# An eleventh 2 MB weight buffer for the third down matrix, in a block of token mixers and 32 experts

## The diff under test

It does three things. The reservation for dynamic transfers, at the start of SBUF, shrinks from 16 KB to 1 KB of each partition. An eleventh 16 KB buffer, `spare`, is set up, and the third down matrix (j = 2) always goes there, as one transfer of 2 MB, behind the first two. With that the buffer of the first up matrix is no longer shared with a down matrix, so its load for the next team is issued together with those of the third and the fourth; only the fourth down matrix is still loaded in quarters into the buffer of the second up matrix.

```diff
@@ -198,6 +198,7 @@
         oRT_slot = nc.alloc_sbuf_tensor_at("oRT_slot", [P, 4096], F32, offset=oRT_at)
+        spare = sb("spare", [P, 4096])
@@ -233,8 +234,8 @@
-        down01_loaded = sem("down01_loaded")
-        down23_loaded = [sem(f"down23_loaded{f}") for f in range(FT)]
+        down012_loaded = sem("down012_loaded")
+        down3_loaded = [sem(f"down3_loaded{f}") for f in range(FT)]
@@ -310,9 +311,10 @@
-        slots = [ring[:, s, :] for s in range(6)] + [oRT_slot[:, :], mid[:, :], store[:, :], hT_slot[:, :]]
-
-        G_AT, U_AT, D_AT = (3, 4, 5, 6), (7, 0, 1, 2), (8, 9, 7, 0)
+        slots = [ring[:, s, :] for s in range(6)] + [oRT_slot[:, :], mid[:, :], store[:, :], hT_slot[:, :],
+                                                         spare[:, :]]
+
+        G_AT, U_AT, D_AT = (3, 4, 5, 6), (7, 0, 1, 2), (8, 9, 10, 0)
@@ -421,17 +423,16 @@
                 load_halves(0, wu_v, U_AT, (2, 3), up_loaded, h)
-            for j in range(2):
+            for j in range(3):
                 load_down(0, j)
...
-            def load_last_two(p, n):
+            def load_last(p, n):
 
                 for f in range(FT):
                     sp.wait_ge(up_half if f < FT // 2 else up_done, n + 1)
-                    for j in (2, 3):
-                        load_down(p, j, f)
+                    load_down(p, 3, f)
@@ -443,15 +444,15 @@
                     load_halves(q, wg_v, G_AT, range(TEAM), gate_loaded, h)
-                load_last_two(p, n)
+                load_last(p, n)
                 for h in range(2):
-                    load_halves(q, wu_v, U_AT, (2, 3), up_loaded, h)
+                    load_halves(q, wu_v, U_AT, (0, 2, 3), up_loaded, h)
                 for h in range(2):
                     sp.wait_ge(down_done[1] if h else down_half, n + 1)
-                    load_halves(q, wu_v, U_AT, (0, 1), up_loaded, h)
-                for j in range(2):
+                    load_halves(q, wu_v, U_AT, (1,), up_loaded, h)
+                for j in range(3):
                     load_down(q, j)
-            load_last_two(NP - 1, passes - 1)
+            load_last(NP - 1, passes - 1)
@@ -1246,9 +1247,9 @@
-                    pe.wait_ge(down01_loaded, 32 * n + 32)
+                    pe.wait_ge(down012_loaded, 48 * n + 48)
                     for f in range(FT):
-                        pe.wait_ge(down23_loaded[f], 32 * n + 32)
+                        pe.wait_ge(down3_loaded[f], 16 * n + 16)
@@ -1276,7 +1277,7 @@
-    nc = _bacc.Bacc("TRN2", target_bir_lowering=False, num_devices=1)
+    nc = _bacc.Bacc("TRN2", target_bir_lowering=False, num_devices=1, dynamic_dma_scratch_size=1024)
```

More of the change, by code:

```diff
@@ L409, in load_down @@
                 dst = slots[D_AT[j]][:, words].rearrange("p (c n) -> p c n", n=D)
-                sp.dma_start(dst, src[:, steps, :]).then_inc(down01_loaded if f is None else down23_loaded[f], 16)
+                sp.dma_start(dst, src[:, steps, :]).then_inc(down012_loaded if f is None else down3_loaded[f], 16)
             sp.wait_ge(chunk_used, CH * (Q_WRET + 2))
```

## The computation

```python
proj = rms_norm(x, g_mix) @ w_in                  # attention q, k, v; retention q, k, v, g; gates
...
x = x + merged @ w_out
h2 = rms_norm(x, g_ffn).reshape(B * S, D)
# hier_moe: the best of 4 groups, then the best 2 of its 8 experts, weighted by gate
y = jnp.zeros((N, D_MODEL), jnp.float32)
for grp in range(N_EXPERT_GROUPS):
    a = jnp.einsum('nd,edf->enf', h, wg[grp])     # w_gate: 32 x 1024 x 512
    u = jnp.einsum('nd,edf->enf', h, wu[grp])     # w_up:   32 x 1024 x 512
    hid = jax.nn.silu(a) * u * gate[:, grp].T[:, :, None]
    y = y + jnp.einsum('enf,efd->nd', hid, wd[grp])   # w_down: 32 x 512 x 1024
x = rms_norm(x + y, g_final)
```

## The kernel as it stood

| | us |
|---|---|
| median of 3 runs | 828.68 (828.01 to 828.89) |
| the profiled execution, its own time | 828.76 |
| its span in the profile | 827.0 |
| PE busy | 598.7 (72%) |
| DVE busy | 247.8 (30%) |
| ACT busy | 216.6 (26%) |
| main transfer queue | 255.36 MB, 81.9% of 16 engines' span |

### One profiled run, no edit

The page is one execution under the profiler, slowest core; times in us unless marked ns, Lnnn a source line. Parts: engine busy times, 40 slices in busy tenths (PEclk is TensorE's granted clock), DMA queues, the critical chain, the costliest instruction groups (busy, mean ns, idle before and its releaser), DMA issues.

```text
span 827.0 us, 12110 instructions
## 1 busy us (share of the span) xinstructions
PE 598.7 (72%) x4486; PEld 426.1 (52%) x4487; DVE 247.8 (30%) x427; ACT 216.6 (26%) x306; POOL 11.2 (1%) x25
## 2 busy tenths in 40 slices
PE   3999999999999999749391490590690680870966
PEld 3999999999999998643140140230320320320321
DVE  6676584756664457340000000000000000000001
ACT  4454544566545434210020010010110200200201
POOL 2000000000000000000000000000000000000000
PEclk9999999999999999859796696695695795895898
DMA  6545526478786557966999999999999999999994
GB/s 207 162 110 140 165 82 180 134 240 247 241 265 188 190 181 257 358 249 257 415 419 419 416 418 421 414 417 421 416 414 423 416 415 420 418 416 418 419 412 171
DMA packets 109348, 255.79 MB, mean 309 GB/s; under 512 B 7952, under 2 KB 69520, under 8 KB 93712
## 3 DMA queue, kind: packets, MB, share of 16 engines
q1 hardware_dynamic: 109040, 255.36, 81.9%
q10 hardware_dynamic: 288, 0.17, 0.1%
HBM read 254.45 MB, written 1.05 MB: 309 GB/s over the span
## 4 chain that ended last, share of the span: by engine, by line
PE 56%; DMA 20%; SPq 17%; issue 3%; DVE 3%; ACT 1%; DVEq 0%; ACTq 0%
PE ps L989 55%; DMA ring<-in_w_down 19%; SPq L401 10%; SPq L410 7%; DMA gain<-in_g_mix 1%; ACT work L561 1%; DVE hn L690 1%; DVE hn L865 0%; ACT work L626 0%; PE ps L1068 0%; PE ps L1092 0%; DVE hn L983 0%; PE ps L1002 0%; DVE hT L698 0%; DVE split L666 0%
## 5 line engine op out<-in xcount | busy, mean ns | idle before, releaser
L989 PE MATMUL ps<-store,work 128*32 128x512 f32 x128 | 73.9, 733 | 183.0 <-DMA ring<-in_w_down 183.0
L989 PE MATMUL ps<-ring,work 128*32 128x512 f32 x896 | 187.0, 613 | 1.0
L666 DVE TENSOR_TENSOR split<-ring,split 128x768 fp32r<-128x768 f32 (+2 forms) x132 | 120.6, 933 | 92.1 <-ACT split L515 91.6
L989 PE MATMUL ps<-hT,split 128*128 128x256 f32 x1152 | 142.2, 286 | 1.8 <-DVE hT L698 1.8
L989 PEld LDWEIGHTS ps<-hT,split 128*128 128x128 f32 x1152 | 140.6, 194 | 2.9 <-issue 2.3
L515 ACT ACTIVATE split<-ring 128x768 fp32r<-128x768 f32 (+2 forms) x132 | 107.4, 825 | 119.5 <-PE ps L989 84.0
L989 PEld LDWEIGHTS ps<-store,work 128*32 128x32 f32 x128 | 15.3, 131 | 233.0 <-issue 215.0
L989 PE MATMUL ps<-mid,work 128*32 128x512 f32 x256 | 130.4, 663 | 0.0
L989 PE MATMUL ps<-split,hT 128*128 128x256 f32 (+2 forms) x672 | 106.4, 316 | 0.0
L989 PEld LDWEIGHTS ps<-split,hT 128*128 128x128 f32 x672 | 98.1, 190 | 4.4 <-issue 0.5
L970 DVE COPY work<-ps 128x512 f32<-128x512 f32 x8 | 5.5, 692 | 260.9 <-PE ps L989 260.9
(11 more groups left out here) (163 smaller groups left out, 459.4 us busy)
## 6 DMA issues: line engine op xcount, KB each, us to landing
ring<-in_w_up SPq DMA_DIRECT2D x48, 1024.0 KB, 17.7
ring<-in_w_gate SPq DMA_DIRECT2D x42, 1024.0 KB, 21.4
ring<-in_w_in SPq DMA_DIRECT2D x96, 192.0 KB, 3.3
oRT_slot<-in_w_gate SPq DMA_DIRECT2D x16, 1024.0 KB, 20.8
mid<-in_w_up SPq DMA_DIRECT2D x16, 1024.0 KB, 14.8
store<-in_w_down SPq DMA_DIRECT2D x8, 2048.0 KB, 22.0
hT_slot<-in_w_down SPq DMA_DIRECT2D x8, 2048.0 KB, 26.7
mid<-in_w_down SPq DMA_DIRECT2D x32, 512.0 KB, 20.2
```

Of the source, the lines that this page charges most:

```text
L666: dve.tensor_tensor(split[:, s, 1, 0:n], raw(s, n), split[:, s, 0, 0:n].bitcast(F32), ALU.subtract).then_inc(lo_ready, 1)
L989: return pe.matmul(o, lhsT=l, rhs=r, start=start, stop=stop, skip_group_check=shared)
```

## Timing with the edit

Change in run time: -0.3%.

| | before | after |
|---|---|---|
| median of 8 runs, us | 828.45 (827.58 to 828.89) | 826.25 (824.82 to 826.53) |
| ratio | | 0.997, 95% interval 0.996 to 0.9981 |
| span of the profiled execution, us | 827.0 | 823.1 |

The kernel became 2.2 us faster, not 5.0 us. The profiled execution is the fastest of the eight, so its span shows more than the medians do.

A forecast was written before the change was run, and what follows sets the result against it. The prediction took weight transfers, with the DMA engines full at 417 GB/s, to set the pace, plus a fixed tail. 828.7 less 5.0 us for 2 MB taken out of the stream gave 823.7 us, between 822.5 and 825.3.

The forecast's parts named there:

- early load: First team's third down matrix, 2 MB, queued behind the loads made before the saturated weight stream: stream 5.0 us shorter.
- the tail stays: End of the kernel: the 12.6 us from the landing of the last transfer to the end stay fixed.
- a full queue gains nothing from another order: Each later pass: the same 24 MB pass in another order, so no gain there.
- The hole: Before the stream, 365 to 375 us: DMA moves next to nothing, so 2.097 MB at 417 GB/s, 5.0 us, fit in.
- the stream start at the same moment: Start of the saturated weight stream: unmoved by the early load, with the stream 5.0 us shorter.
- The strongest way to the other side: Second up matrix waits for the down product; queue dry 2.5 us in seven turns adds 17.5, 841 us; slower 0.04.
- the 14.67 us: Last turn: transfers still queued when the last load was issued, taken as slack far over 2.5 us.
- The reservation: Smaller reservation for dynamic transfers: changes no transfer that these queues show.

## Looking back

### Why the prediction was wrong

The prediction was 823.7 us: 828.7 less 5.0 us for 2 MB taken out of the saturated weight stream, with everything else unchanged. The time was 826.25 us. The direction was right and the gain was less than half of the forecast.

- **The main cause.** The early load gave its 5.0 us, and a longer end of the last team took more than half of them back: its last product starts 3.6 us later in the stream of transfers. With the quarters of the third down matrix put back and the early load kept, the kernel took 822.82 us, 5.5 us under the 828.28 us before and 3.4 us under the changed kernel. With the early load alone taken out of the changed kernel it took 830.84 us, 2.6 us over the kernel before.
- **What failed: "the tail stays".** The prediction took the time from the last landing to the end (12.6 us) as fixed. It is not; it depends on what the last product still has to do when the last bytes land. Counted from the end of the transfers, some 2 us ahead of that landing, to the end of the kernel the traces have 14.6 us before and 17.4 us after, 2.8 us more.
- **How the tail grew.** Before, the product could start its first quarter as soon as the first two down matrices and the first quarters of the other two were there; 6 quarters of 0.52 MB (3.15 MB) were still to come, and the product ran beneath them. After the change it waits for three whole matrices and one quarter, and only 3 quarters (1.57 MB) are still to come. 1.57 MB at 417 GB/s are 3.8 us by which the product starts later in the stream. The traces show it: the product began 5.5 us ahead of the end of the transfers before, and 1.8 us ahead of it after, 3.7 us less. (6 quarters would be 7.5 us and 3 quarters 3.8 us; both starts come some 2 us later than that, as the landing is seen that much after the bytes.) Four traces agree. From the first load of the stream to the start of the last product are 428.21 us before, 426.86 after, 423.25 with the early load and the quarters, and 431.74 with the new order and no early load: the early load is worth 4.9 or 5.0 us, and the order costs 3.5 or 3.6, whichever pair is taken.
- **What comes back is not settled.** In the two profiled executions the product itself took 8.51 us and not 9.55, because it no longer waited for its pieces; -5.0 + 3.7 - 1.0 = -2.3 us, near the 2.2 us of the medians. But this last term hangs on when TensorE's clock comes back. With the new order and the early load taken out the product did not wait for its pieces either, its clock came back 5.1 us after its start and not 3.0, and it took 9.54 us; with the old order and the smaller reservation alone, with the clock back after 5.3 us, it took 9.65. So 0.1 to 1.0 us come back, and the price of the order would lie between 2.5 and 3.5 us; the times gave 2.6 and 3.4. That the clock decides between these two is argued, not shown, as each kernel has one trace.
- **Where it was to be seen.** In the trace of the kernel before, the chain of waits ended in a transfer and then one quarter of a product (1.92 us, 16 instructions): the rest of the product had run beneath the last transfers, because these came in the order in which the product used them. The diff widens the wait ahead of the whole product from two matrices to three, and it moves half of the quarters to the front. The prediction argued that a full queue gains nothing from another order; that holds for the rate of the stream and not for its last 6 MB.
- **The hole: right.** The prediction put the 2 MB into a stretch before the stream in which the engines moved next to nothing. From 360 to 370 us they moved 3.6 MB where they had moved 1.7 MB, and the stream had not to carry them: from its first load to the end of the transfers it took 433.7 us before and 428.6 after. The prediction also had the stream start at the same moment; in the profiled execution it started 1.6 us earlier, which the prediction did not reckon with. Nothing ties this to the early load, since with that taken out the stream started at 376.95 us, earliest of all, and with the quarters put back at 378.12. What moved it, beyond the clock, is not shown.
- **The stream does not run dry: right.** The strongest way to the other side was a queue that empties in each turn because one up matrix waits for the end of the down product. The stretches from 430 to 480 and from 730 to 780 us still show a DMA share of 1.02, at 419 and 418 GB/s, and from 395 to 795 us the mean is 418 GB/s as before. The argument for it was somewhat too strong: of the 14.67 us that it took as queued transfers, bytes moved for 12.7 us, from 799.7 to 812.4.
- **The reservation: right.** The prediction expected nothing from the smaller reservation. Alone it measured 828.50 against 828.28 us, ratio 1.0003 (0.9993 to 1.0012). The Trainium skill, on the page "SBUF — State Buffer", section "SBUF size: 192, 224, or 256?", counts these 16 KiB as room for the descriptor rings of the software path, and this run agrees with that: the weight transfers of this kernel stand in the profile as a hardware queue, and the kernel's time did not move.
- **The quarters cost no rate.** With the third matrix in quarters of 0.52 MB, so that a sixth of the stream's bytes comes in such quarters, the stream ran at 419 and 418 GB/s, the same as with whole matrices of 2.1 MB, where a twelfth does. The Trainium skill, on the page "DMA: Bandwidth & Descriptors", section "Rules for kernel authors", asks for 1 MiB or more in a transfer for the highest bandwidth; in a queue that is kept full, the traces of this case show no loss from that sixth, at half that size.

### What to carry to other kernels

Where transfers set the pace, as here, a buffer more was worth the bytes that it let into a hole of the queue, at the rate of the full queue (2.1 MB at 417 GB/s, 5.0 us); and the end was set by what was still to be computed when the last bytes landed. So look separately at the order of the last loads: let the last product start on its first pieces, and let the pieces land in the order of use. Here a whole-matrix load in place of quarters cost 2.6 to 3.4 us, over half of what the early load had brought, although it took nothing from the rate of the stream in the seven turns before.

### What the runs showed of the hardware that was not expected

- After the change TensorE stood idle for 7.3 us while it waited for the last down matrices, and its granted clock was 0.50 (1.2 GHz) when the product began; the first instructions start 0.85 us apart (803.98, 804.83, 805.69) and the last ones 0.43 us apart, at clock 1.00 (2.4 GHz). Sixteen steps at 0.43 us would be 6.9 us, and the product took 8.51: an estimate from these rows is that the lower clock costs some 1.6 us at the end of this kernel. With the early load taken out of it the clock came back later, and the same product took 9.54 us, which by the same estimate makes 2.6 us.
- The start of the stream moved between the traces by up to 1.8 us (376.95 to 378.72 us). The work of TensorE ahead of it began at nearly the same time (366.97 us after the change, 367.37 before), and its clock came back from 0.50 in the microsecond from 370 us after the change and from 373 us before it (windows before, then after; PEclk is the third figure from the end):

```profile
370.00:371.00 1.00, 1.00 (x7) 1.00 (x6) 0.00 (x0) 0.00 (x0) 0.00 (x0) 0.50 0.00 0
...
373.00:374.00 1.00, 1.00 (x9) 0.92 (x8) 0.07 (x1) 0.08 (x1) 0.00 (x0) 0.99 0.00 0
```

```profile
370.00:371.00 1.00, 1.00 (x10) 1.00 (x10) 0.00 (x0) 0.47 (x1) 0.00 (x0) 0.95 0.00 0
```

- The times of the changed kernel lie in two groups, three from 824.8 to 825.5 and five from 826.1 to 826.5 us, and the profiled execution is of the first. Whether the second group is the one with the later clock stays open, as none of it was traced, and the mean clock on record is 0.862 in runs of both groups. The Trainium skill, on the page "TensorE: Matmul & The Clock Gate", part "The HAM clock gate", states that the number of matmuls at the lower clock differs from run to run of one kernel; with one trace of each kernel no run here shows that. The nearest to it are the kernel before and the same kernel with the smaller reservation: from the start of the last product the clock came back after 3.0 us in the one and after 5.3 in the other.
